# The sample rows of the projection behind the merge, computed on four column groups and summed by one matmul

**Profiler page.** One profiled execution on the slowest core, in us unless ns is written; L12 is line 12 of the kernel. 1 busy time (PEld: TensorE's weight loads), 2 busy tenths in 40 slices (PEclk: granted clock), 3 DMA queues, 4 the chain that ended last, 5 costly groups with the idle time before them and its releaser, 6 DMA issues.

```text
span 2741.2 us, 24229 instructions
## 1 busy us (share of the span) xinstructions
PE 1922.0 (70%) x8502; PEld 1146.5 (42%) x8502; DVE 1472.6 (54%) x3330; ACT 481.0 (18%) x1274; POOL 1175.6 (43%) x1179
## 2 busy tenths in 40 slices
PE   7997999989989987488765765997124234434676
PEld 3444776668665556466533443554001001100212
DVE  3344367751148778579866443023698976653001
ACT  1123155531021223133311100011000100001011
POOL 2101011100015344334355565546476777677672
PEclk9897799989999995689977887998557566756998
DMA  6535246544349777757577998999999999999994
GB/s 239 195 139 195 100 171 213 193 157 156 138 173 359 255 275 254 284 186 249 208 288 287 362 348 325 407 402 361 372 406 410 409 409 409 369 409 407 394 399 169
DMA packets 189864, 786.89 MB, mean 287 GB/s; under 512 B 22160, under 2 KB 26576, under 8 KB 178480
## 3 DMA queue, kind: packets, MB, share of 16 engines
q0 software_dynamic: 161152, 588.44, 57.2%
q1 hardware_dynamic: 17424, 174.24, 16.6%
q10 hardware_dynamic: 11168, 22.66, 2.2%
HBM read 757.67 MB, written 27.59 MB: 286 GB/s over the span
## 4 chain that ended last, share of the span: by engine, by line
PE 37%; DVE 17%; DMA 14%; POOL 11%; issue 6%; ACT 3%; ACTq 0%; POOLq 0%; DVEq 0%
PE bank L2550 15%; POOL mem L1469 11%; DMA mem<-in_peer_v,mem 9%; DVE mem L2354 7%; PE bank L2801 5%; PE bank L780 4%; DMA mem<-in_peer_u,mem 4%; PE bank L2570 3%; PE bank L2721 2%; PE pair L2847 2%; DVE mem L2004 1%; PE pair L2627 1%; PE bank L831 1%; PE bank L798 1%; PE bank L2847 1%
## 5 line engine op out<-in xcount | busy, mean ns | idle before, releaser
L1469 POOL DMA_INDIRECT mem<-in_peer_u,mem x520 | 576.8, 1109 | 729.1 <-DVE mem L2354 377.9
L2801 PE MATMUL bank<-mem 128*32 128x512 f32 x2048 | 354.1, 830 | 604.5 <-DMA mem<-in_peer_v,mem 603.0
L1469 POOL DMA_INDIRECT mem<-in_peer_v,mem x520 | 513.3, 987 | 277.2 <-issue 140.6
L2550 PE MATMUL bank<-mem 128*128 128x264 f32 (+1 forms) x2688 | 619.5, 391 | 17.9 <-DVE mem L2022 16.0
L2550 PEld LDWEIGHTS bank<-mem 128*128 128x128 f32 x2688 | 519.3, 195 | 127.9 <-issue 28.0
L2801 PEld LDWEIGHTS bank<-mem 128*32 128x32 f32 x2048 | 75.4, 135 | 837.6 <-issue 833.2
L2354 DVE CUSTOM_DVE_ANT_0 mem<-mem,pair 128x1024 f32<-128x1024 f32 x256 | 302.4, 1217 | 169.3 <-DMA mem<-in_peer_u,mem 132.6
L2354 DVE CUSTOM_DVE_ANT_1 mem<-mem 128x1024 f32<-128x1024 f32 x256 | 301.2, 1221 | 84.1 <-DMA mem<-in_peer_u,mem 81.4
L780 PE MATMUL bank<-mem 128*128 128x512 f32 x576 | 269.9, 627 | 2.0 <-DVE mem L666 1.0
L780 PEld LDWEIGHTS bank<-mem 128*128 128x128 f32 x576 | 115.6, 205 | 146.0 <-issue 145.0
L2570 PE MATMUL bank<-mem 128*128 128x512 f32 x256 | 114.9, 602 | 0.0
(11 more groups left out here) (333 smaller groups left out, 2182.3 us busy)
## 6 DMA issues: line engine op xcount, KB each, us to landing
mem<-in_stream SPq DMA_DIRECT2D x74, 2048.0 KB, 8.7
mem<-in_peer_u,mem POOLq DMA_INDIRECT x520, 8.5
mem<-in_peer_v,mem POOLq DMA_INDIRECT x520, 10.0
mem<-in_cache POOLq DMA_DIRECT2D x32, 256.0 KB, 4.8
mem<-in_state_ssm POOLq DMA_DIRECT2D x16, 512.0 KB, 5.5
mem<-bc_spill POOLq DMA_DIRECT2D x8, 1024.0 KB, 5.4
out_ssm_sample<-mem POOLq DMA_DIRECT2D x16, 512.0 KB, 5.0
out_kv<-mem ACTq DMA_DIRECT2D x9, 512.0 KB, 10.3
```

Of the source, the lines that this page charges most:

```text
L1469: nc.gpsimd.indirect_dma_start(buf, None, ins[table], bass.IndirectOffsetOnAxis(idx, 0)).then_inc(arrived, 16)
L2550: last = nc.tensor.matmul(out[:, cols], w[:, width * k + P * t:width * k + P * t + P], src[:, k, cols], start=(k == 0), stop=(k == n_k - 1))
L2801: last = nc.tensor.matmul(acc[half][32 * j:32 * j + 32, :], wide[(group // 8) % 2][:, at:at + 32], row_buf[ROWS["v", i][0]][:, 512 * half: ...
```

**Timings so far.**

| | before |
|---|---|
| median of 3 runs | 2743.21 us (2739.74 to 2750.22) |
| profiled execution | 2743.03 us |
| its span | 2741.2 us |
| mean granted TensorE clock | 0.821 |
| PE busy | 1922.0 us (70%) |
| DVE busy | 1472.6 us (54%) |
| ACT busy | 481.0 us (18%) |
| POOL busy | 1175.6 us (43%) |

**Reference program.**

```python
merged = jax.nn.sigmoid(ga) * out_a + jax.nn.sigmoid(gb) * out_b
mo = jnp.einsum('bld,de->ble', merged, w_out)       # (rows, 1024) x (1024, 1024)
...
x = x + mo
x = x + peer(rmsnorm(x, norm_ffn[i]), w_peer_q[i], peer_keys1[i], peer_keys2[i], peer_u[i], peer_v[i])
```

**Modification.** Only the first pass is changed. The sample rows' product of each `w_out` block takes 32 stationary columns instead of 8 and spreads its eight matmuls over four groups of 32 output rows, so that the bank holds four partial sums. ScalarE copies the bank to `zs_part`, and one more matmul with the 0/1 matrix `sum8` (128x8) adds the four partial sums into bank 2 or 3, from where VectorE adds them to `x_s`. The sample unit of j = 0 stays behind its two tiles; that of j = 1 moves ahead of its two tiles, and the two sums follow tile 0 and tile 1 of j = 1. Semaphores `zs_kept` and `zs_sum` are renamed `part_kept` and `part_sum` and count on.

```diff
@@ ScalarE, merge, after the gates
+                else:
+                    for j in range(2):
+                        unit = FIRST[0, "out", j] + (T if j == 0 else 0)
+                        act.wait_ge(a["proj_ready"], unit + 1)
+                        if j:
+                            act.wait_ge(a["part_sum"], 5)
+                        nc.scalar.copy(zs_part, bank[unit % 2][:, :]).then_inc(a[f"proj_free{unit % 2}"], 1)
+                        evacuated(unit)
+                        act.sem_inc(a["part_kept"], 1)
@@ VectorE, merge
                 for j in range(2):
-                    for t in list(range(T)) + [4] * (p == 0):
-                        unit = FIRST[p, "out", j] + (T if t == 4 else t)
-                        r = rows_of(t)
+                    for t in range(T):
+                        unit = FIRST[p, "out", j] + t + (p == 0 and j == 1)
                         dve.wait_ge(a["proj_ready"], unit + 1)
...
-                        if j == 0 and t == 4:
-                            dve.wait_ge(a["xs_in"], 16)
-                        xs = (x_s if t == 4 else x[:, t])[:, 512 * j:512 * j + 512]
-                        nc.vector.scalar_tensor_tensor(xs, bank[unit % 2][0:r, :], 0.5, xs, ALU.mult,
+                        xs = x[:, t, 512 * j:512 * j + 512]
+                        nc.vector.scalar_tensor_tensor(xs, bank[unit % 2][:, :], 0.5, xs, ALU.mult,
                                                        ALU.add).then_inc(a[f"proj_free{unit % 2}"], 1)
...
+                        elif j:
+                            if t == 0:
+                                dve.wait_ge(a["xs_in"], 16)
+                            dve.wait_ge(a["part_sum"], 5 + t)
+                            xs = x_s[:, 512 * t:512 * t + 512]
+                            nc.vector.scalar_tensor_tensor(xs, bank[2 + t][0:N_S, :], 0.5, xs, ALU.mult,
+                                                           ALU.add).then_inc(a["x_ready"], 1)
@@ TensorE
+            def sample_out(j, u):
+
+                w, out = next_unit((0, "out", j), u)
+                for k in range(8):
+                    at = 32 * (k % 4)
+                    last = nc.tensor.matmul(out[at:at + 32, :], merged[:, k, 0:32], w[:, 512 * k:512 * k + 512],
+                                            start=(k < 4), stop=(k >= 4), skip_group_check=True)
+                last.then_inc(a["proj_ready"], 1)
+
@@ TensorE, merge
                 for j in range(2):
-                    for t in range(T + (p == 0)):
-                        w, out = next_unit((p, "out", j), t)
-                        r, cols = (N_S, slice(0, N_S)) if t == T else (P, tile_cols(t))
+                    if p == 0 and j:
+                        sample_out(j, 0)
+                    for t in range(T):
+                        w, out = next_unit((p, "out", j), t + (p == 0 and j == 1))
                         for k in range(8):
-                            last = nc.tensor.matmul(out[0:r, :], merged[:, k, cols], w[:, 512 * k:512 * k + 512],
-                                                    start=(k == 0), stop=(k == 7))
+                            last = nc.tensor.matmul(out[:, :], merged[:, k, tile_cols(t)],
+                                                    w[:, 512 * k:512 * k + 512], start=(k == 0), stop=(k == 7))
                         last.then_inc(a["proj_ready"], 1)
...
+                        elif j:
+                            pe.wait_ge(a["part_kept"], 5 + t)
+                            nc.tensor.matmul(bank[2 + t][0:N_S, :], m.sum8, zs_part, start=True, stop=True).then_inc(
+                                a["part_sum"], 1)
+                    if p == 0 and j == 0:
+                        sample_out(j, T)
```

More of the change, by code:

```diff
@@ L1322, in mixer_and_peer @@
                  "tap_ready", "pad_ready", "tails", "conv_ready",
-                 "tanh_ready", "xc_ready", "z_tanh", "z_ready", "zs_part", "zs_kept", "zs_sum", "zs_tanh", "zs_ready",
+                 "tanh_ready", "xc_ready", "z_tanh", "z_ready", "zs_part", "part_kept", "part_sum", "zs_tanh", "zs_ready",
                  "turn_ready", "turn_free", "xdt_ready", "acs_ready",
@@ L1571, in sample_part @@
                 if j:
-                    act.wait_ge(a["zs_sum"], j)
-                nc.scalar.copy(zs_part, bank[3][:, :]).then_inc(a["zs_kept"], 1)
+                    act.wait_ge(a["part_sum"], j)
+                nc.scalar.copy(zs_part, bank[3][:, :]).then_inc(a["part_kept"], 1)
             def sample_gate(j):
-                act.wait_ge(a["zs_sum"], j + 1)
+                act.wait_ge(a["part_sum"], j + 1)
                 if j:
@@ L2574, in sample_sum @@
             def sample_sum(j):
-                pe.wait_ge(a["zs_kept"], j + 1)
+                pe.wait_ge(a["part_kept"], j + 1)
                 for q in range(4):
@@ L2578, in sample_sum @@
                                             stop=True)
-                last.then_inc(a["zs_sum"], 1)
+                last.then_inc(a["part_sum"], 1)
             def units_of(p, g, point):
```

**Effect.** The kernel needs nearly the same time, 0.28% less.

| | before | after |
|---|---|---|
| median of 13 runs each | 2743.17 us (2736.35 to 2750.22) | 2734.38 us (2730.55 to 2741.78) |
| profiled execution | 2743.03 us | 2735.40 us |
| its span | 2741.2 us | 2733.6 us |
| mean granted TensorE clock | 0.821 | 0.819 |
| PE busy | 1922.0 us | 1916.4 us |

The ratio of after to before is 0.9972, with a 95% interval from 0.9961 to 0.9984. On 2743.17 us that is 7.7 us less, between 4.4 and 10.7 us. The kernel became faster by 0.28%.

A forecast was written before the change was run, and what follows sets the result against it. TensorE was taken to set the pace in the output projection, with VectorE waiting on every unit. The sum -13.92 + 3.84 + 1.74 + 1.0 = -7.3 us gave 2736 us, range 2727 to 2744.

The forecast's parts named there:

- What is removed, 13.92 us: First-pass output projection: the two old sample units, 6.96 us each on TensorE, go away, saving 13.92 us.
- The four-group products, 3.84 us: Output projection, TensorE: two new four-group products add 3.84 us, from 1.92 us for the same form in the z projection.
- Two sums and one wait, 1.74 + 1.0 us: Output projection: two summing matmuls of two passes each add 1.74 us; tile 1's wait in the second block adds 1.0.
- The first copy hides, the last addition is no longer: Output projection: ScalarE's first copy hides under the second sample unit; VectorE's last addition stays as long as before.
- The shift arrives at the end nearly whole: From the last addition through scores and gathers to the end: the -7.3 us arrives nearly whole, giving about 2736 us.
- The rival, a clock that stays at half behind the head: Behind the head: half clock doubles 22 us, giving about 2758 us; chance 0.05 for slower by over 0.5%.

**Why the prediction held.**

The main cause: in the first pass of the output projection the two sample units (the products of the eight sample rows with the two weight blocks) took 6.96 us apiece on a TensorE that everything behind waits for; with the matmuls of each spread over four groups of 32 output rows the pair takes 3.57 us. After paying 2.7 us for the sums and a wait, the stretch from the projection's first matmul to the head's first square is 7.50 us shorter (42.66 to 35.16 us). The end came 7.7 us earlier by the ratio of 0.9972 (0.9961 to 0.9984), between 4.4 and 10.7 us, so the shift arrives whole within the noise. The prediction was 2736 us, with a sum of -7.3 us, and most of the chance on a change within 0.5%; the measured median is 2734.38 us. The mechanism held. Three small terms of the sum were each off by 0.2 to 0.3 us, in both directions; that their total came out so close is in part luck.

- **What is removed, 13.92 us:** right. With the four-group form alone, without sums, copies or a new order, a sample unit took 1.89 us and the stretch fell by 10.19 us, where 13.92 - 3.84 = 10.08 us was the sum. Issuing the old units four times over added 41.21 us, 13.74 us for each of the three added pairs.
- **The four-group products, 3.84 us:** 3.57 us. The size was twice the 1.92 us recorded for the same form in the z projection. Such a recorded time is a little more than what a product costs: with the four-group form alone the next tile started 737.18 - 735.33 = 1.85 us after a product recorded at 1.92 us, and in the changed kernel the two products back to back took 3.57 us. The ratio of old unit to new is 6.96 / 1.89 = 3.7 for four groups. TensorEngine Tiling (Array Packing) in the Trainium skill, section Theoretical Speedup, gives up to four times for a dimension of at most 32; the trace comes near it.
- **Two sums and one wait, 1.74 + 1.0 us:** 2.7 us, with the sums dearer and the wait shorter than forecast. The first sum and the wait took 1.76 us together, of which TensorE stood 0.73 us; the first sum thus cost 1.03 us, and the second delayed the last addition by 0.95 us, against 0.87 us each in the sum. No run shows the 1.0 us for the wait: its 0.73 us are ScalarE's copy of 0.58 us with 0.10 us before it and 0.06 us behind it. By these parts the stretch would be 13.92 - 3.57 - 2.71 = 7.64 us shorter instead of 7.50; of the rest, tile 1 behind the first sum took 7.06 us (748.84 to 755.90), where the additions of two tiles in a row came 6.81 us apart. The wait is there because both sample units go through one buffer: ScalarE may copy the second only when the first has been summed, and tile 1 needs that unit's bank. The section PSUM Bottleneck of the same page of the Trainium skill says that PSUM copies may become the bottleneck once tiling has made TensorE faster. Here one copy stood on the path, but because of the shared buffer and not because ScalarE was too slow: a copy took 0.58 us, and a four-group product 1.8 us. A second buffer was not tried.
- **The first copy hides, the last addition is no longer:** right. The first copy ended at 739.02, before tile 0 followed the second sample unit at 740.01, and the last addition took 0.68 us before and after.
- **The shift arrives at the end nearly whole:** right, and this was the open step, since the gathers pace much of what follows. The first gather came 7.50 us earlier, counted from the first matmul, and the second pass's last addition 7.47 us. Adding 41.21 us at the same place moved the end by 42.8 us (37.3 to 48.5), and the four-group form alone, 10.19 us shorter in the stretch, moved it by 13.7 us (9.0 to 18.4). The reason is order: the scores that name the first rows to gather, and all of TensorE's second pass, stand behind this projection. Before its first gather GpSimd stood idle for 215.53 us in the kernel before, released at last by the row indices that VectorE takes from these scores. So the gathers start later or earlier with the projection, and the runs show no slack behind it that uses up the shift.
- **The rival, a clock that stays at half behind the head:** it did not occur. The granted clock is 1.00 in the projection, 0.70 over the head and 1.00 (the higher level, 2.4 GHz) over the 55 us behind it, in the kernel after as in the one before.
- **The place of the units:** moving the second sample unit ahead of its tiles, in its old form, changed the time by a factor of 1.0003 (0.9987 to 1.0020) and the stretch by 0.08 us. The new order alone gains nothing in the stretch; it lets the sums stand behind tile 0 and tile 1. The new form with its sums in the old order was not run, so what the order saves there is not shown.

The medians of the kernels before and after differ by 8.8 us, and the profiled execution gained 9.73 us from the first matmul to its end, against 7.50 us in the stretch. The extra lies within the interval and within the scatter of single executions, and nothing in the runs ties it to the change.

**What to carry to other kernels.**

A product whose stationary side, the operand held in the array, has only a few columns can cost as much as a full one: here 6.96 us with 8 columns, and 6.81 to 7.07 us from addition to addition for a tile with 128. Where it stands on the path, splitting its contraction (the dimension that is summed over) across four column groups can pay even after the partial sums are added up, here 7.5 of 10.2 us kept. Read the price of the form from a place in the same trace that already uses it, and count the buffers that the extra step passes through, since one shared buffer can put a wait back, here 0.73 us. Before trusting a small gain ahead of a long gather stage, ask whether that stage starts from the result; a dose of extra work at the same place, several times the gain, shows how much of a shift arrives.

**What was not expected of the hardware.**

The program ahead of the projection is the same in all five profiled kernels, yet the projection's first matmul came at 714.57 us in one and at 722.51 us in another, a scatter as large as the effect. Part of it goes with the granted clock early in the span. The windows of the kernel before (columns as above, granted clock third from the end):

```profile
60.00:120.00 60.00, 56.74 (x184) 26.27 (x183) 19.96 (x37) 10.46 (x28) 9.17 (x18) 0.91 0.58 218
```

And of the kernel with the order alone, which was the earliest:

```profile
60.00:120.00 60.00, 56.07 (x198) 26.38 (x196) 21.89 (x41) 11.05 (x29) 11.11 (x21) 0.97 0.62 231
```

At a granted clock of 0.97 instead of 0.91 TensorE got through 198 recorded matmul passes instead of 184 in the same 60 us, with identical code. Why the clock differed, and what the rest of the scatter is, stays open: the other three executions, at 0.91 as well, reached the projection at 721.40 to 722.51 us, the kernel before at 720.38 us. An absolute time of one profile is therefore no measure of a change of 7 us; distances from a common point just ahead of the change are, and gave -7.50 us twice, at the first square and at the first gather. The four runs of the kernel with the fourfold units lay within 0.6 us of each other, while the 17 of the kernel before beside them spread over 16.3 us; why is open.
